# The feed-forward stage's 3-tap convolution: from diagonal matmuls to a scaled ScalarE copy and two VectorE multiply-adds per tile

## The chip, the cores and the metric

The kernel runs on all 8 cores of one Trainium2 chip. Each core computes one element of the batch (2048 tokens) with all weights; the cores exchange nothing. The metric is the device time in microseconds of the slowest core. Each core has TensorE for matmuls (PE in the rows; PEld is its weight load), VectorE (DVE), ScalarE (ACT), GpSimd (POOL), which here only issues the weights' DMAs, and SyncE (SP).

## What is computed

Two layers; each is a token-mixing sub-layer and then a gated feed-forward sub-layer (D_MODEL 1024, D_FF 2816). The change is in the second. From the reference:

```python
def causal_dwconv(x, w, b=None):
    """Depthwise causal conv over positions. x (B,S,C), w (K,C): y[t] = sum_k w[k] x[t-K+1+k]."""
...
        h = rmsnorm(x, norm_ffn_pre[l])
        up = causal_dwconv(h @ w_up[l].astype(dt), ffn_conv_w[l])      # K = 3
        gate, val = jnp.split(up, 2, axis=-1)
        f = (jax.nn.silu(gate) * val) @ w_down[l].astype(dt)
        x = x + rmsnorm(f, norm_ffn_post[l])
```

So every one of the 2 x 2816 channels is convolved over time with its own three weights, between the up projection and the gate.

## The kernel before

The feed-forward stage of a layer (from L812) runs in four quarters of 512 tokens (`for qt`, L819). A quarter begins with the norm and transposes (`prenorm`, L434) that fill `HT`, bf16, channels on partitions. Then comes a loop over 22 tiles j of 128 gate channels and 128 value channels, and then the down projection: 4 token tiles x 2 halves, each 22 accumulating matmuls over the 22 tiles of `ACTT` with `WD`, with `postnorm` (L458) behind. A quarter ends with `AR.pop()`, a barrier of all engines.

A tile has two parts. `up_front(j)` (L828) takes the weight block, brings two columns of history from `FH` into the first two columns of `ug` and `uv` (gate and value; zeros in the quarter 0), builds six 128x128 diagonal matrices `dg` on VectorE out of the identity and the columns of `PV` that hold the convolution's weights, runs 8 + 8 matmuls of 512 columns into two PSUM banks, copies both banks to `ug` and `uv` as bf16 on ScalarE, and saves their last two columns to `FH` on VectorE. `up_tail(j)` (L852) runs the convolution as 3 + 3 matmuls with the diagonals, the moving operand being `ug` or `uv` shifted by 0, 1 and 2 columns, into two more banks; then Silu of the gate on ScalarE, and its product with the value on VectorE into `ACTT`. The loop is software-pipelined by one tile: front(j+1) stands ahead of tail(j) in program order on every engine.

What sets the order: each engine runs its instructions in the order in which they are written, and `Sched` (L27) puts a semaphore wait in front of an instruction for each producer or earlier reader that is not yet known to be done. VectorE and ScalarE also wait for their own earlier results. Buffers: `PSF` has 6 banks of 512 columns, taken in turn (`pf`, L341). `ug`, `uv`, `dg` and the Silu's output `sl` have two buffers each (`Rot`, L372), so tile j+2 reuses those of tile j. Weights stream through a ring of three slots (`RING`, `wblock`, L361): when front(j) takes its block, the load of block j+1 stands issued on GpSimd's queue, and each load waits there until TensorE is done with the block that was in the slot. In quarter 0 the 11 blocks of `WD` are issued on the same queue, one at every second tile (`wd_maybe`, L864). The source is f32, the destination bf16; a ring block and a `WD` block are 128x2048 bf16, 512 KB.

Of the kernel before, what the change touches and what calls it, by code (L numbers as in the profile page):

```python
# [292 lines left out]
def build(n_layers=NL, dbg=()):  # L293
# [11 lines left out]
    S = Sched(nc)  # L305
# [35 lines left out]
    def pf():  # L341
        b = st["pf"] % 6
        st["pf"] += 1
        return PSF[:, b, :], "pf%d" % b
# [38 lines left out]
    def ACT(out, in_, func, r, w, **kw):  # L383
        S.op("act", lambda e: e.activation(out=out, in_=in_, func=func, **kw), r, w)  # L384

    def TT(out, in0, in1, op, r, w):
        S.op("dve", lambda e: e.tensor_tensor(out=out, in0=in0, in1=in1, op=op), r, w)  # L387

    def TS(out, in0, s1, s2, op0, op1, r, w):
        if op1 is None:  # L390
            S.op("dve", lambda e: e.tensor_scalar(out=out, in0=in0, scalar1=s1, scalar2=None, op0=op0), r, w)  # L391
        else:
            S.op("dve", lambda e: e.tensor_scalar(out=out, in0=in0, scalar1=s1, scalar2=s2, op0=op0, op1=op1), r, w)
# [76 lines left out]
    for l in range(n_layers):  # L470
# [348 lines left out]
        for qt in range(4):  # L819
            AR.push()  # L820
            HNv = ACTT[:, 0:8, :].rearrange("p a b -> p (a b)").rearrange("p (t d) -> p t d", d=1024)
            prenorm(l, [qt * 4 + a for a in range(4)], PV_FFNPRE, HT, HNv, lambda i: ["actt%d" % (2 * i), "actt%d" % (2 * i + 1)])
            htr = ["ht%d_0" % kc for kc in range(8)]
            UGR = Rot("ug", [514], BF16)
            UVR = Rot("uv", [514], BF16)
            DGF = Rot("dgf", [6, 128], BF16)
            slR = Rot("sl", [512], F32)
            def up_front(j):  # L828
                W, wr = wblock(l, "up%d" % j)
                ug, ugr = UGR.get()  # L830
                uv, uvr = UVR.get()
                if qt == 0:
                    MEMSET(ug[:, 0:2], 0.0, [ugr + "h"])
                    MEMSET(uv[:, 0:2], 0.0, [uvr + "h"])
                else:
                    CP(ug[:, 0:2], FH[:, j, 0:2], ["fh%d" % j], [ugr + "h"])
                    CP(uv[:, 0:2], FH[:, j, 2:4], ["fh%d" % j], [uvr + "h"])
                dg, dgr = DGF.get()
                for k in range(3):
                    TS(dg[:, k, :], ident_f, PV[:, PV_FGW + j * 3 + k:PV_FGW + j * 3 + k + 1], None, ALU.mult, None, ["cst", "pv"], [dgr + str(k)])  # L840
                    TS(dg[:, 3 + k, :], ident_f, PV[:, PV_FVW + j * 3 + k:PV_FVW + j * 3 + k + 1], None, ALU.mult, None, ["cst", "pv"], [dgr + str(3 + k)])
                pg_, pgr_ = pf()
                MM([(pg_, W[:, kc, 0:128], HT[:, kc, 0:512], kc == 0, kc == 7) for kc in range(8)], htr + [wr], [pgr_])
                pv2, pv2r = pf()
                MM([(pv2, W[:, kc, 128:256], HT[:, kc, 0:512], kc == 0, kc == 7) for kc in range(8)], htr + [wr], [pv2r])
                ACT(ug[:, 2:514], pg_, AF.Copy, [pgr_], [ugr])
                ACT(uv[:, 2:514], pv2, AF.Copy, [pv2r], [uvr])
                CP(FH[:, j, 0:2], ug[:, 512:514], [ugr, ugr + "h"], ["fh%d" % j])
                CP(FH[:, j, 2:4], uv[:, 512:514], [uvr, uvr + "h"], ["fh%d" % j])
                return (j, ug, ugr, uv, uvr, dg, dgr)  # L850

            def up_tail(ctx):  # L852
                j, ug, ugr, uv, uvr, dg, dgr = ctx
                pcg, pcgr = pf()
                MM([(pcg, dg[:, k, :], ug[:, k:k + 512], k == 0, k == 2) for k in range(3)],
                   [dgr + "0", dgr + "1", dgr + "2", ugr, ugr + "h"], [pcgr])
                pcv, pcvr = pf()
                MM([(pcv, dg[:, 3 + k, :], uv[:, k:k + 512], k == 0, k == 2) for k in range(3)],
                   [dgr + "3", dgr + "4", dgr + "5", uvr, uvr + "h"], [pcvr])
                sl_, slr = slR.get()  # L860
                ACT(sl_, pcg, AF.Silu, [pcgr], [slr])
                TT(ACTT[:, j, :], pcv, sl_, ALU.mult, [pcvr, slr], ["actt%d" % j])

            def wd_maybe(j):  # L864
                nonlocal wd_issued
                if qt == 0 and j % 2 == 1 and wd_issued < 11:
                    c = wd_issued
                    o, kc_, n_ = offs["wd%d" % c]
                    S.dma("pool", lambda e, o_=WD[:, 2 * c:2 * c + 2, :].rearrange("p k (a b) -> p (k a) b", b=512),
                          i_=wst_d[l, :, o:o + 2048].rearrange("p (a b) -> p a b", b=512): e.dma_start(out=o_, in_=i_),  # L870
                          "wd", writes=["wd"])
                    wd_issued += 1

            uctx = up_front(0)
            for j in range(NFF):
                wd_maybe(j)
                nctx = up_front(j + 1) if j + 1 < NFF else None
                up_tail(uctx)
# [43 lines left out]
```

How the kernel before makes its waits and increments, by code:

```python
                    def body(eng):  # L130
                        for waits, fn, inc in self.prog[eng_name]:
                            for d, v in waits:
                                eng.wait_ge(sems[d], v)
                            if fn is None:
                                continue
                            ins = fn(eng)
                            if inc is not None:
                                kind, name, n = inc
                                ins.then_inc(sems[name] if kind == "eng" else sems["dma:" + name], n)
```

## Time and profile before

| | |
|---|---|
| Median of 3 runs | 3403.13 us (3402.18 to 3825.11) |
| Profiled execution, slowest core | 3394.3 us (all cores 3382.3 to 3394.3) |
| TensorE busy | 2760.2 us, 12476 matmuls |
| VectorE busy | 1414.1 us, 4445 instructions |
| ScalarE busy | 1030.6 us, 1825 instructions |
| Diagonal builds (L391, 128x128) | 1600, 330.5 us of VectorE, 1056 of them in this stage |
| Matmuls with a moving operand of the arena | 3796, 859.9 us busy |
| Mean granted TensorE clock | 0.90 |

Times in the rows are in us from the span's start, durations in us or, as means, in ns. Matmuls overlap, so the busy time of one (about 380 ns) is more than their distance. The eight quarters of the feed-forward stage lie at about 1043, 1210, 1377 and 1543 us (layer 0) and 2705, 2881, 3053 and 3227 us (layer 1), where each one's first front matmul starts.

### The profile page before, as it was taken

To read this page: it belongs to the slowest core of one execution; us is meant where nothing else is said; L and a number is where in the kernel's file an instruction comes from. 1 tells how busy PE (TensorE), PEld (TensorE's weight loads), DVE (VectorE), ACT (ScalarE), POOL (GpSimd) and SP (SyncE) were. 2 spreads that over 40 slices of the span, in tenths; PEclk is the share of its full clock that TensorE was granted. 3 is DMA by queue.
4 is the path that set the end of the run, shared out by engine and by line. 5 is a ranking of instruction groups with operands and counts; after the bars stand their busy time and mean duration, and the time that the engine had idled before them with its cause. 6 is when DMAs were issued, how large, how long until landed. Compare 5 with 4: busy or idle time off the path is not lost.

```text
span 3394.3 us, 41546 instructions; the slowest of 8 cores (3382.3 to 3394.3 us)
## 1 busy us (share of the span) xinstructions
PE 2760.2 (81%) x12476; PEld 1257.4 (37%) x12724; DVE 1414.1 (42%) x4445; ACT 1030.6 (30%) x1825; POOL 151.2 (4%) x290
## 2 busy tenths in 40 slices
PE   3688796697897979898966879777879796979797
PEld 1333343343343434343432324333324343434343
DVE  3423445424454343434343334553334543434343
ACT  1421322422223232323234132323132332323232
POOL 0000000000001000000000000000000010101010
PEclk9899897798898989898977979888989898989898
DMA  6030333030427552525231204231114292626251
GB/s 177 16 54 13 76 66 70 2 67 1 87 49 125 87 87 50 89 49 94 52 72 21 47 13 92 38 72 35 33 37 81 44 167 58 112 51 106 56 100 44
DMA packets 51274, 219.60 MB, mean 65 GB/s; under 512 B 5104, under 2 KB 5360, under 8 KB 43888
## 3 DMA queue, kind: packets, MB, share of 16 engines
q0 software_dynamic: 41184, 187.71, 31.3%
q1 hardware_dynamic: 9872, 29.21, 2.6%
q8 instruction: 109, 1.79, 0.2%
q14 instruction: 109, 0.89, 0.1%
HBM read 396.21 MB, written 8.39 MB: 119 GB/s over the span
## 4 chain that ended last, share of the span: by engine, by line
PE 71%; DVE 11%; issue 7%; ACT 6%; DMA 3%; DVEq 0%; SPq 0%; ACTq 0%; POOLq 0%
PE PSF L402 70%; ACT arena L384 4%; DVE arena L387 2%; DVE arena L396 2%; DVE arena L391 2%; DMA RING<-wst 1%; PE PSB L406 1%; DVE RS L396 1%; ACT HT L384 1%; DVE arena L411 1%; DMA PVt<-pv 1%; DMA out<-X 1%; DVE SMALL L599 1%; ACT SMALL L410 1%; DVE SMALL L411 0%
## 5 line engine op out<-in xcount | busy, mean ns | idle before, releaser
L402 PE MATMUL PSF<-HT,RING 128*128 128x512 bf16 x6016 | 1418.1, 387 | 72.9 <-ACT arena L384 33.0
L384 ACT ACTIVATE arena<-PSF 128x512 bf16<-128x512 f32 (+2 forms) x1024 | 610.2, 597 | 1533.2 <-PE PSF L402 1236.3
L402 PE MATMUL PSF<-arena 128*128 128x512 bf16 (+2 forms) x3796 | 859.9, 372 | 167.3 <-DVE arena L387 68.8
L402 PEld LDWEIGHTS PSF<-HT,RING 128*128 128x128 bf16 x6144 | 608.3, 99 | 825.9 <-issue 130.3
L387 DVE TENSOR_TENSOR arena<-PSF,arena 128x512 f32<-128x512 f32 (+1 forms) x592 | 403.3, 690 | 679.4 <-PE PSF L402 447.4
L402 PEld LDWEIGHTS PSF<-arena 128*128 128x128 bf16 (+1 forms) x3868 | 368.2, 98 | 614.3 <-issue 189.3
L391 DVE TENSOR_SCALAR arena<-CST,PVt 128x128 bf16<-128x128 f32 x1600 | 330.5, 279 | 68.0 <-PE PSF L402 68.0
L406 PE MATMUL PSB<-IDB,arena 128*128 128x128 bf16 x704 | 94.6, 298 | 300.3 <-DVE arena L391 243.9
L356 POOL DMA_DIRECT2D RING<-wst x264 | 139.5, 529 | 3166.6 <-PE PSF L402 1501.1
L399 DVE COPY FH<-arena 128x2 bf16<-128x2 bf16 x352 | 60.5, 172 | 375.0 <-ACT arena L384 373.8
L402 PE MATMUL PSF<-arena,RING 128*128 128x512 bf16 x752 | 196.0, 380 | 0.8
L406 PEld LDWEIGHTS PSB<-IDB,arena 128*128 128x128 bf16 x704 | 70.3, 134 | 331.5 <-issue 320.7
L387 DVE TENSOR_TENSOR arena<-arena 128x512 f32<-128x512 f32 (+1 forms) x192 | 133.0, 693 | 71.6 <-ACT arena L384 54.7
L402 PE MATMUL PSF<-RING,HT 128*128 128x512 bf16 x492 | 144.4, 455 | 2.6 <-issue 2.1
L410 ACT ACT_TABLE_LOAD x52 | 66.7, 1283 | 174.4 <-DVE SMALL L391 160.1
L384 ACT ACT_TABLE_LOAD x57 | 73.1, 1283 | 138.0 <-DVE arena L387 67.0
L402 PE MATMUL PSF<-RING,arena 128*128 128x512 bf16 x500 | 110.5, 379 | 0.6
L402 PEld LDWEIGHTS PSF<-arena,RING 128*128 128x128 bf16 x768 | 75.6, 99 | 92.6 <-issue 3.5
L384 ACT ACTIVATE arena<-PSF,PVt 128x512 bf16<-128x512 f32 x64 | 40.5, 683 | 217.3 <-PE PSF L402 206.4
L387 DVE TENSOR_TENSOR SMALL<-SMALL 128x1 f32<-128x1 f32 x64 | 10.0, 156 | 216.3 <-ACT arena L384 216.3
L396 DVE SCALAR_TENSOR_TENSOR arena<-PSF,SMALL,GBC 128x512 f32<-128x512 f32 x128 | 95.7, 748 | 7.3 <-DVE SMALL L411 1.4
L387 DVE TENSOR_TENSOR X<-X,arena 128x512 f32<-128x512 f32 x128 | 88.6, 693 | 14.0 <-DVE arena L396 0.9
(49 smaller groups left out, 845.1 us busy)
## 6 DMA issues: line engine op xcount, KB each, us to landing
RING<-wst POOLq DMA_DIRECT2D x192, 512.0 KB, 5.5
RING<-wst POOLq DMA_DIRECT2D x32, 1152.0 KB, 8.3
RING<-wst POOLq DMA_DIRECT2D x24, 1024.0 KB, 7.9
RING<-wst POOLq DMA_DIRECT2D x16, 768.0 KB, 6.4
arena<-wst POOLq DMA_DIRECT2D x22, 512.0 KB, 9.7
X<-x SPq DMA_DIRECT2D x4, 2048.0 KB, 20.6
arena<-rope SPq DMA_DIRECT2D x16, 512.0 KB, 8.5
out<-X SPq DMA_DIRECT2D x4, 2048.0 KB, 7.0
```

What stands on the lines that cost most here:

```text
L356: S.dma("pool", lambda e: e.dma_start(out=RING[:, s, 0:cols].rearrange("p (a b) -> p a b", b=512), in_=wst_d[l, :, o:o + cols].rearrange(" ...
L384: S.op("act", lambda e: e.activation(out=out, in_=in_, func=func, **kw), r, w)
L387: S.op("dve", lambda e: e.tensor_tensor(out=out, in0=in0, in1=in1, op=op), r, w)
L391: S.op("dve", lambda e: e.tensor_scalar(out=out, in0=in0, scalar1=s1, scalar2=None, op0=op0), r, w)
L396: S.op("dve", lambda e: e.scalar_tensor_tensor(out=out, in0=in0, scalar=sc, in1=in1, op0=op0, op1=op1), r, w)
L399: S.op("dve", lambda e: e.tensor_copy(out=out, in_=in_), r, w)
L402: S.pe([(lambda e, o=o, a=a, b=b, s0=s0, s1=s1: e.matmul(o, lhsT=a, rhs=b, start=s0, stop=s1)) for (o, a, b, s0, s1) in specs], r, w)
L406: S.pe([(lambda e, o=o, a=a: e.transpose(out=o, in_=a, identity=IDB[:])) for (o, a) in specs], r, w)
L410: S.op("act", lambda e: e.activation(out=out, in_=in0, func=AF.Sqrt), r, [tag])
L411: S.op("dve", lambda e: e.reciprocal(out=out, in_=out), [tag], w)
L599: S.op("dve", lambda e, o_=SM_[:, 40 + h * 6:46 + h * 6], i_=obank(h): e.bn_stats(out=o_, in_=i_), [obr(h)], ["bst%d" % h])
```

## The change

The diagonals `dg` and the convolution's matmuls go, and with them two PSUM banks per tile. Instead `up_front` has ScalarE read each bank a second time: a copy scaled by the weight of tap 2 (the current position) into a new f32 tile, `ag` or `av` (two buffers each). `up_tail` adds the other two taps on VectorE, in place: `ag = ug[shifted by 1] * w1 + ag`, then `ag = ug[shifted by 0] * w0 + ag`; Silu reads `ag` from SBUF, the same two steps make `av`, and the product is taken from `av` and `sl`. The plain copies to `ug` and `uv` stay, since the shifted taps and `FH` read them. The arena grows from 85 to 88 KB.

```diff
-    AR = Arena(nc, S, 85 * 1024)
+    AR = Arena(nc, S, 88 * 1024)
...
-            DGF = Rot("dgf", [6, 128], BF16)
+            AGR = Rot("ag", [512], F32)
+            AVR = Rot("av", [512], F32)
...
-                dg, dgr = DGF.get()
-                for k in range(3):
-                    TS(dg[:, k, :], ident_f, PV[:, PV_FGW + j * 3 + k:PV_FGW + j * 3 + k + 1], None, ALU.mult, None, ["cst", "pv"], [dgr + str(k)])
-                    TS(dg[:, 3 + k, :], ident_f, PV[:, PV_FVW + j * 3 + k:PV_FVW + j * 3 + k + 1], None, ALU.mult, None, ["cst", "pv"], [dgr + str(3 + k)])
...
                 ACT(ug[:, 2:514], pg_, AF.Copy, [pgr_], [ugr])
                 ACT(uv[:, 2:514], pv2, AF.Copy, [pv2r], [uvr])
+                ag, agr = AGR.get()
+                av, avr = AVR.get()
+                ACT(ag, pg_, AF.Copy, [pgr_, "pv"], [agr], scale=PV[:, PV_FGW + j * 3 + 2:PV_FGW + j * 3 + 3])
+                ACT(av, pv2, AF.Copy, [pv2r, "pv"], [avr], scale=PV[:, PV_FVW + j * 3 + 2:PV_FVW + j * 3 + 3])
...
-                pcg, pcgr = pf()
-                MM([(pcg, dg[:, k, :], ug[:, k:k + 512], k == 0, k == 2) for k in range(3)],
-                   [dgr + "0", dgr + "1", dgr + "2", ugr, ugr + "h"], [pcgr])
...
+                for k in (1, 0):
+                    STT(ag, ug[:, k:k + 512], PV[:, PV_FGW + j * 3 + k:PV_FGW + j * 3 + k + 1], ag, ALU.mult, ALU.add,
+                        [ugr, ugr + "h", agr, "pv"], [agr])
                 sl_, slr = slR.get()
-                ACT(sl_, pcg, AF.Silu, [pcgr], [slr])
-                TT(ACTT[:, j, :], pcv, sl_, ALU.mult, [pcvr, slr], ["actt%d" % j])
+                ACT(sl_, ag, AF.Silu, [agr], [slr])
+                for k in (1, 0):
+                    STT(av, uv[:, k:k + 512], PV[:, PV_FVW + j * 3 + k:PV_FVW + j * 3 + k + 1], av, ALU.mult, ALU.add,
+                        [uvr, uvr + "h", avr, "pv"], [avr])
+                TT(ACTT[:, j, :], av, sl_, ALU.mult, [avr, slr], ["actt%d" % j])
```

VectorE's order in the loop of a later quarter, before: one tile from the history copies (`arena<-FH`, into `ug` and `uv`) to those of the next. All tiles of the loop lie in the tensor `arena`; `s_act`, `s_dve` and `s_pe` are waits for ScalarE, VectorE itself and TensorE.

```order
L399 COPY arena<-FH 128x2 x2
L391 TENSOR_SCALAR arena<-CST,PVt 128x128 x6
L399 COPY FH<-arena 128x2 [waits s_act,s_dve] x2
L387 TENSOR_TENSOR arena<-PSF,arena 128x512 [waits s_pe,s_act]
L399 COPY arena<-FH 128x2 x2
```

And the same place in the changed kernel:

```order
L399 COPY arena<-FH 128x2 x2
L399 COPY FH<-arena 128x2 [waits s_act,s_dve] x2
L396 SCALAR_TENSOR_TENSOR arena<-arena,PVt 128x512
L396 SCALAR_TENSOR_TENSOR arena<-arena,PVt 128x512 [waits s_dve]
L396 SCALAR_TENSOR_TENSOR arena<-arena,PVt 128x512
L396 SCALAR_TENSOR_TENSOR arena<-arena,PVt 128x512 [waits s_dve]
L387 TENSOR_TENSOR arena<-arena 128x512 [waits s_dve,s_act]
L399 COPY arena<-FH 128x2 x2
```

The six builds of tile j+1, which waited for nothing, are gone; behind the copies out of tile j+1 stand the four multiply-adds of tile j, the second of each pair waiting for the first and the product for the last.

ScalarE's order from the norm of the second quarter into its loop, before. `HT<-PSB,PVt` are the norm's last copies, and the long group is the two copies and the Silu of each tile, which all read `PSF`:

```order
L384 ACTIVATE HT<-PSB,PVt 128x512 [waits s_pe] x4
L384 ACTIVATE arena<-PSF 128x512 [waits s_pe] x5
L384 ACTIVATE arena<-PSF 128x512 [waits s_pe,s_act,s_dve] x2
L384 ACTIVATE arena<-PSF 128x512 [waits s_pe]
L384 ACTIVATE arena<-PSF 128x512 [waits s_pe,s_act,s_dve] x58
```

And one tile of the loop in the changed kernel, from the copies of tile j+2 to the Silu of tile j+1 and on:

```order
L384 ACTIVATE arena<-PSF 128x512 [waits s_pe]
L384 ACTIVATE arena<-PSF 128x512 [waits s_pe,s_dve]
L384 ACTIVATE arena<-PSF,PVt 128x512 [waits s_act]
L384 ACTIVATE arena<-PSF,PVt 128x512 [waits s_dve]
L384 ACTIVATE arena<-arena 128x512 [waits s_dve]
L384 ACTIVATE arena<-PSF 128x512 [waits s_pe]
```

The copy to `uv` now waits for VectorE (the value multiply-adds of two tiles before read that buffer), as does the scaled copy to `av` (its product of two tiles before) and the Silu (its gate multiply-adds), which waited for TensorE.

## Rows read from the trace of the kernel before

**Rows 1.** The page's first part: busy us (share of the span) xinstructions.
```profile
PE 2760.2 (81%) x12476; PEld 1257.4 (37%) x12724; DVE 1414.1 (42%) x4445; ACT 1030.6 (30%) x1825; POOL 151.2 (4%) x290
```

**Rows 2.** Chain of waits in order of time, layer 0's second quarter: start us, us, what.
```profile
1288.10 10.74 PE PSF L402 x49
1298.89 10.74 PE PSF L402 x49
...
1317.23 0.70 DVE arena L387
...
1318.07 3.61 PE PSF L402 x16
```

**Rows 3.** Timeline, one tile there: start us, us, engine, line, operation, out<-in, count.
```profile
1301.27 3.61 PE L402 MATMUL PSF<-HT,RING 128*128 128x512 bf16 x16
...
1302.30 0.23 DVE L399 COPY arena<-FH 128x2 bf16<-128x2 bf16 x2
1302.43 1.26 DVE L391 TENSOR_SCALAR arena<-CST,PVt 128x128 bf16<-128x128 f32 x6
...
1304.72 1.46 PE L402 MATMUL PSF<-arena 128*128 128x512 bf16 x6
...
1306.02 3.61 PE L402 MATMUL PSF<-HT,RING 128*128 128x512 bf16 x16
```

**Rows 4.** Timeline of VectorE in a `postnorm`.
```profile
1190.92 0.16 DVE L411 RECIPROCAL SMALL<-SMALL 128x1 f32<-128x1 f32 x1 [0.40 <-ACT SMALL L410]
1191.19 0.75 DVE L396 SCALAR_TENSOR_TENSOR arena<-PSF,SMALL,GBC 128x512 f32<-128x512 f32 x1
1192.04 0.69 DVE L387 TENSOR_TENSOR X<-X,arena 128x512 f32<-128x512 f32 x1
1192.65 0.75 DVE L396 SCALAR_TENSOR_TENSOR arena<-PSF,SMALL,GBC 128x512 f32<-128x512 f32 x1
```

**Rows 5.** Groups by form: line, operation, shapes, count | busy us, mean ns | idle.
```profile
L384 ACT ACTIVATE arena<-PSF 128x512 f32<-128x512 f32 x432 | 257.9, 597 | 501.8 <-PE PSF L402 490.1 <-ACT arena L384 2.0 <-DVE arena L387 1.7
...
L387 DVE TENSOR_TENSOR arena<-arena 128x512 bf16<-128x512 f32 x128 | 88.7, 693 | 65.0 <-ACT arena L384 54.7 <-DVE arena L387 0.5
...
L384 ACT ACTIVATE HT<-PSB,PVt 128x512 bf16<-128x512 bf16 x64 | 44.0, 687 | 94.9 <-PE PSB L406 88.3 <-DMA PVt<-pv 6.6
...
L391 DVE TENSOR_SCALAR arena<-X,SMALL 128x1024 bf16<-128x1024 f32 x64 | 43.5, 748 | 1.3
```

**Rows 6.** Line 396's forms: count: duration ns min/median/max, first and last start us.
```profile
L396 DVE SCALAR_TENSOR_TENSOR arena<-arena x8: 679/680/680, 339.4 to 2514.6; 1x512 f32<-1x512 f32 x8
```

**Rows 7.** Timeline of all engines, start of layer 0's second quarter.
```profile
1210.31 9.07 PE L402 MATMUL PSF<-HT,RING 128*128 128x512 bf16 x31 [1.12 <-DVE arena L391]
...
1220.25 0.18 DVE L399 COPY FH<-arena 128x2 bf16<-128x2 bf16 x1 [1.56 <-ACT arena L384]
```

**Rows 8.** Timeline of TensorE in layer 0's second retention stage; idle time in brackets.
```profile
602.67 0.29 PE L402 MATMUL PSF<-arena 64*128 64x128 bf16 x4 [3.64 <-ACT arena L384]
```

**Rows 9.** Stretches: length, busy us and instructions per engine, PEclk, DMA share, GB/s.
```profile
590.00:603.80 13.80, 7.91 (x47) 3.86 (x46) 5.63 (x22) 6.38 (x11) 0.00 (x0) 1.00 0.33 58
603.80:610.60 6.80, 5.65 (x22) 2.69 (x23) 3.62 (x16) 1.46 (x2) 0.00 (x0) 0.50 0.00 0
2723.00:2768.00 45.00, 44.50 (x203) 19.78 (x206) 20.26 (x100) 16.65 (x28) 7.56 (x15) 1.00 1.01 167
```

**Rows 10.** Layer 0's first quarter: timelines, landing of 1049.31's block, then DMA issues.
```profile
1042.86 9.37 PE L402 MATMUL PSF<-HT,RING 128*128 128x512 bf16 x31 [0.74 <-DVE arena L414]
...
1049.31 0.53 POOL L356 DMA_DIRECT2D RING<-wst  x1 [19.41 <-PE PSF L402]
...
DMA to landing us min/median/max: 6.1/6.1/6.1
...
1151.02 2.32 PE L402 MATMUL PSF<-arena 128*128 128x512 bf16 x10 [1.20 <-DVE arena L387]
...
RING<-wst POOLq DMA_DIRECT2D x20, 512.0 KB, 7.3
arena<-wst POOLq DMA_DIRECT2D x10, 512.0 KB, 9.4
```

More of the change, by code:

```diff
@@ L847, in up_front @@
                 ACT(uv[:, 2:514], pv2, AF.Copy, [pv2r], [uvr])
+                ag, agr = AGR.get()
+                av, avr = AVR.get()
+                ACT(ag, pg_, AF.Copy, [pgr_, "pv"], [agr], scale=PV[:, PV_FGW + j * 3 + 2:PV_FGW + j * 3 + 3])
+                ACT(av, pv2, AF.Copy, [pv2r, "pv"], [avr], scale=PV[:, PV_FVW + j * 3 + 2:PV_FVW + j * 3 + 3])
                 CP(FH[:, j, 0:2], ug[:, 512:514], [ugr, ugr + "h"], ["fh%d" % j])
                 CP(FH[:, j, 2:4], uv[:, 512:514], [uvr, uvr + "h"], ["fh%d" % j])
-                return (j, ug, ugr, uv, uvr, dg, dgr)
+                return (j, ug, ugr, uv, uvr, ag, agr, av, avr)
             def up_tail(ctx):
-                j, ug, ugr, uv, uvr, dg, dgr = ctx
-                pcg, pcgr = pf()
-                MM([(pcg, dg[:, k, :], ug[:, k:k + 512], k == 0, k == 2) for k in range(3)],
-                   [dgr + "0", dgr + "1", dgr + "2", ugr, ugr + "h"], [pcgr])
-                pcv, pcvr = pf()
-                MM([(pcv, dg[:, 3 + k, :], uv[:, k:k + 512], k == 0, k == 2) for k in range(3)],
-                   [dgr + "3", dgr + "4", dgr + "5", uvr, uvr + "h"], [pcvr])
-                sl_, slr = slR.get()
-                ACT(sl_, pcg, AF.Silu, [pcgr], [slr])
-                TT(ACTT[:, j, :], pcv, sl_, ALU.mult, [pcvr, slr], ["actt%d" % j])
+                j, ug, ugr, uv, uvr, ag, agr, av, avr = ctx
+                for k in (1, 0):
+                    STT(ag, ug[:, k:k + 512], PV[:, PV_FGW + j * 3 + k:PV_FGW + j * 3 + k + 1], ag, ALU.mult, ALU.add,
+                        [ugr, ugr + "h", agr, "pv"], [agr])
+                sl_, slr = slR.get()
+                ACT(sl_, ag, AF.Silu, [agr], [slr])
[3 more added lines that the diff above has]
+                TT(ACTT[:, j, :], av, sl_, ALU.mult, [avr, slr], ["actt%d" % j])
             def wd_maybe(j):
```

## The prediction

> **What bounds the kernel now.** I read the page's shares first: TensorE is busy 81% of the span, VectorE 42% [rows 1]. A share over the whole span mixes stages, so the chain of waits comes next, over one quarter of the feed-forward stage: nearly all of it is a string of matmul pieces, 10.74 us for 49 matmuls and hardly a gap between, and only at the quarter's end does it step to VectorE's last multiplication (1317.23), from which the down projection starts at 1318.07 [rows 2]. So in these quarters TensorE sets the pace. The timeline of one tile gives the price: front matmuls start at 1301.27, the six diagonal ones at 1304.72, the next front at 1306.02. That is 3.45 us for 16 matmuls (0.216 each), 1.30 us for 6, and a pitch of 4.75 us per tile [rows 3]. There are 22 tiles in a quarter, 4 quarters in a layer, 2 layers: 176 tiles.
>
> **What is removed.** Six diagonal matmuls per tile: 1.30 us of TensorE, 228 us over 176 tiles. That would be the gain if TensorE stayed the bound at 3.45 us. On VectorE the six diagonal builds go too: spaced 0.20 us, 1.26 us for the row [rows 3].
>
> **What is added on ScalarE.** Per tile two copies scaled by a column of PVt. The nearest row is a copy out of PSUM scaled by such a column, 687 ns; one without takes 597 ns [rows 5]. The tile then costs 2 x 0.60 + 2 x 0.69 + 0.60 for the Silu, about 3.2 us. That is below both pitches, so ScalarE only matters for order: it is in-order and now holds Silu(j) ahead of the copies of j+2.
>
> **What is added on VectorE.** Four multiply-adds per tile. The nearest row is the same operation, 128x512 with a column scalar, at 0.75 us; its other input comes from PSUM there [rows 4]. From below the price is bounded by the all-SBUF one without a column, 680 ns [rows 6], and mixed bf16 and f32 inputs cost a two-tensor operation nothing (693 ns) [rows 5]. I take 0.75. What counts is start to start, and that depends on whether the next instruction waits for this one. The same rows show both: multiply-add to the addition that reads its result 1191.19 to 1192.04, 0.85; addition to an independent instruction 1192.04 to 1192.65, 0.61, that is 0.08 less than its own 0.69. An independent successor of a multiply-add then comes after 0.67. In the new order, one tile on VectorE is: two history copies in and two out. The copy out waits for the copy in (a dependent small pair is 0.27 apart, 1190.92 to 1191.19), independent copies are 0.065 apart (a pair before the diagonal builds takes 1302.30 to 1302.43 [rows 3]), so 0.27 + 0.065 + 0.07 = 0.41 to the first multiply-add. Then 0.85 (second waits for the first), 0.67 (value half, independent), 0.85, 0.85 (the multiplication waits), 0.61 to the next history copy. Sum 4.24 us per tile.
>
> So **VectorE becomes the bound at 4.24 us**, in place of TensorE's 4.75: of the 1.30 us removed, 0.79 goes into TensorE's new waiting. I checked that VectorE is not held up in turn. With the first multiply-add of tile j at 0, the value multiply-adds end at 3.12 (2.37 + 0.75); only then may ScalarE overwrite that uv buffer (two buffers, tile j+2): about 3.2 to 3.8, and VectorE's copy out of uv is due at 4.16. The Silu's input is ready at 1.6 and its output needed at 3.22. The margin on uv is 0.2 to 0.3 us; if ScalarE came later than that, the copy out would wait, and the multiply-adds of j+1 behind it. TensorE's fronts then run ahead until the six banks (three tiles) are full, and each waits about 0.8 us.
>
> **One quarter, start and end.** In the second quarter the second copy out of tile 1 starts at 1220.25 [rows 7]; up to there the change alters nothing that is late (the two scaled copies lie in ScalarE's idle time, the table load for the Silu before it is needed). First multiply-add 1220.32; 21 pitches of 4.24 are 89.04; tile 21 has no history copies of a next tile before it, -0.41; from its first multiply-add to the down projection 0.85 + 0.67 + 0.85 + 0.85 + 0.69 + 0.15 (multiplication's end to matmul) = 4.06. Down projection at 1313.0, before 1318.07: 5.1 us earlier. But TensorE ends its last front about four tiles before that, and stands still some 15 us. What a long pause costs is in the rows: behind a pause of 3.64 us that ends at 602.67 [rows 8] the granted clock is 0.50, that is 1.2 GHz [rows 9]; and at a quarter's start, also after a pause, 31 matmuls take 9.07 and 9.37 us [rows 7, 10] where 2.4 GHz gives 31 x 0.216 and the last one's end, 6.9. So 2.2 to 2.5, say 2.4 us, which the down projection now pays and did not before. Net 2.7 us per quarter, in six quarters 16 us.
>
> **The first quarter of each layer** also loads the down weights: 20 ring blocks and 10 down blocks of 512 KB [rows 10], three per two tiles. In the same quarter of layer 1, where blocks queue, the DMA engines are busy 1.01 and move 167 GB/s [rows 9]: 0.524 MB / 167 GB/s = 3.14 us a block, 4.7 us a tile. So this quarter cannot go faster than it does. The block issued at 1049.31 is tile 3's and lands 6.1 later, 1055.4 [rows 10]; tile 21's comes 18 ring blocks and 9 down blocks behind it, 27 x 3.14, at 1140.2; front 3.45, ScalarE's copies and the copy out 0.9, tail of tile 20 3.83, tail of tile 21 4.06: down projection at 1152.4, before 1151.02. A loss of 1.4, because two VectorE tails now follow the last block instead of 12 matmuls; with the 2.4 of the slow clock 3.8 us, twice 7.6.
>
> **Sum.** -16 + 7.6 = -8.4 us on the profiled 3394.3 us; the median of the runs is 3403.13, 8.8 above that span. Forecast 3403.1 - 8.4 = 3394.7, **3395 us**. Each 0.1 us of VectorE's pitch is worth 0.1 x 22 x 6 = 13 us.
>
> **Rivals.**
> (A) The multiply-adds are much cheaper than 0.75 and TensorE stays the bound. A single-input operation does 128x1024 f32 in the same 0.75 us [rows 5], so VectorE can go twice as fast on some forms; against it, every two-tensor row of this size is at 0.68 to 0.75. At 0.75 - 0.27 = 0.48 VectorE needs 3.2 a tile and TensorE's 3.45 is the pitch: 20 x 1.30 = 26 us less a quarter, with 2.7 back for the longer tail and 2.4 for the clock 21: 3403 - 126 + 8 = 3285. Chance of this, and of any price under 0.62 that leaves VectorE the bound but below 3335 us: 0.07.
> The Trainium skill, "VectorE: DVE Perf Modes", section on the TRN2 errata, tabulates SBUF-to-SBUF work at 58 cycles plus one per element, 594 ns here; an estimate from that page is a pitch of 3.62 and about 3403 - 98 + 8 = 3313. The 680 ns row contradicts it.
> (B) The DMA engines don't hold the first quarters. For: the share is the time that packets took, and three blocks per two tiles of 4.75 us are 166 GB/s, so the 167 may be no more than what was asked for. Against: the share stays over 1 for 45 us, and blocks take 7.3 and 9.4 us to land where the first of the quarter takes 6.1 [rows 10], so they queue. Then those quarters gain too, about 7.2 (set-to-zero in place of copies in saves 0.1 a tile) less 2.4, twice: 3403 - 16 - 9.6 = 3377. Chance 0.15.
> (C) Slower: TensorE's clock falls inside the loop. It now stops once per tile, for 0.8 us of 4.24. For: the pause of 3.64 us was followed by 1.2 GHz [rows 8, 9]. Against: up to 603.8 us, that pause within it, TensorE was busy 7.9 of 13.8 us and the granted clock was still 1.00 [rows 9]; the new loop has 3.45 of 4.24. It decides as soon as the fronts need over 4.24 us, that is when 23% of the matmuls run at 0.43 instead of 0.216. With half of them slow the pitch is 5.1; against 4.75 that is 22 x 0.4 = 9 us a quarter, and with the longer tail 13, in all eight 105: 3508 us; all slow, 16 x 0.43 = 6.9, over 3700. Chance 0.05.
> The Trainium skill, "TensorE: Matmul & The Clock Gate", section "A second HAM failure mode: psum-queue depth-cycling", says that short TensorE pauses between groups that cycle through PSUM banks make the clock swing between its two levels; by that rule it is (C).
> (D) The multiply-adds or their hand-overs cost more: with no overlap between independent instructions 0.85 and 0.80 replace 0.67 and 0.61, pitch 4.6, +50 us on the forecast, 3445; at 4.75 3462, and beyond that the first quarters follow. Chance 0.13, a quarter of it beyond 2%.
> My forecast itself has 0.60.
>
> **Range.** The lower bound of the multiply-add (0.68) takes 0.28 off the pitch, -37 us: 3358. The upper one is part of (D). 3360 to 3430 holds the forecast, (B) and half of (D); left out are (A), (C) and the rest of (D), 0.18. A comparison of this kernel can tell about 2% from no change (68 us, below 3335 or above 3471): faster 0.07 (A), slower 0.08 (C and a part of D), within 0.85.
>
> **What would show it.** Right: in a later quarter, fronts of 16 matmuls 4.2 to 4.3 us apart with a pause of 0.8 us released by ScalarE; VectorE without idle time, multiply-adds of 0.75; the chain in VectorE instead of TensorE; the down projection's first matmuls at clock 0.50; in the first quarters a pitch of 4.7 with TensorE waiting for ring blocks. Wrong: VectorE idle before the copies out (the uv buffer), a multiply-add far from 0.75, a granted clock of 0.50 inside the loop, or first quarters as fast as the others.

## The result, and the profile after

The changed kernel takes 3454.53 us (median of five runs; the kernel before 3403.13 beside it). The ratio is 1.0147, with a 95% interval of 1.0129 to 1.0165: slower by 1.5%, which is under 2% but clear of no change, and 24 us above the upper end of the forecast range. Comparisons here and below use executions in which neither die (cores 0 to 3, 4 to 7) ran at a lowered clock; of e2, e5 and e6 there was only one, and the rows of e4 are from core 2, on the die that kept its clock.

The page of the kernel after: its span, its first part, the chain that ended last by engine, and the group of the multiply-adds (line, engine, operation, shapes, count | busy us, mean ns | idle before and its releaser).

```profile
span 3448.8 us, 38898 instructions; the slowest of 8 cores (3428.0 to 3448.8 us)
...
PE 2598.8 (75%) x11668; PEld 1154.9 (33%) x11668; DVE 1705.5 (49%) x4093; ACT 1223.6 (35%) x2177; POOL 151.3 (4%) x290
...
PE 51%; DVE 25%; issue 10%; DMA 7%; ACT 6%; DVEq 1%; SPq 0%; ACTq 0%; POOLq 0%
...
L396 DVE SCALAR_TENSOR_TENSOR arena<-arena,PVt 128x512 f32<-128x512 bf16 x704 | 512.3, 748 | 38.8 <-DVE arena L396 2.3
```

The same chain on the page of the kernel before:

```profile
PE 71%; DVE 11%; issue 7%; ACT 6%; DMA 3%; DVEq 0%; SPq 0%; ACTq 0%; POOLq 0%
```

Against [rows 1] TensorE lost 161 us of busy time and VectorE gained 291. A quarter of the chain now lies on VectorE, where it was a ninth. The multiply-add costs 748 ns, as forecast.

One tile on VectorE in layer 0's second quarter (timeline: start us, us, engine, line, operation, out<-in, count, and in brackets the idle time before it and its releaser; neighbours of one kind are one row):

```profile
1289.73 2.27 DVE L396 SCALAR_TENSOR_TENSOR arena<-arena,PVt 128x512 f32<-128x512 bf16 x3
1292.17 0.69 DVE L387 TENSOR_TENSOR arena<-arena 128x512 bf16<-128x512 f32 x1 [0.17 <-DVE arena L396]
1292.78 0.23 DVE L399 COPY arena<-FH 128x2 bf16<-128x2 bf16 x2
1293.12 0.47 DVE L399 COPY FH<-arena 128x2 bf16<-128x2 bf16 x2
1293.47 2.27 DVE L396 SCALAR_TENSOR_TENSOR arena<-arena,PVt 128x512 f32<-128x512 bf16 x3
1296.19 0.75 DVE L396 SCALAR_TENSOR_TENSOR arena<-arena,PVt 128x512 f32<-128x512 bf16 x1 [0.46 <-DVE arena L396]
1297.12 0.69 DVE L387 TENSOR_TENSOR arena<-arena 128x512 bf16<-128x512 f32 x1 [0.17 <-DVE arena L396]
```

From the first copy in (1292.78) to the first multiply-add (1293.47) it is 0.69 us, where the prediction has 0.41. TensorE, same quarter:

```profile
1307.65 3.61 PE L402 MATMUL PSF<-HT,RING 128*128 128x512 bf16 x16 [0.98 <-ACT arena L384]
1312.24 3.61 PE L402 MATMUL PSF<-HT,RING 128*128 128x512 bf16 x16 [0.98 <-ACT arena L384]
1334.54 10.80 PE L402 MATMUL PSF<-arena 128*128 128x512 bf16 x37 [18.68 <-DVE arena L387]
```

Fronts are 4.59 us apart, against 4.75 before [rows 3] and the forecast 4.24, and TensorE stands still 18.68 us ahead of the down projection. The first quarter of layer 0 (TensorE, then GpSimd's DMA issues):

```profile
1066.27 8.75 PE L402 MATMUL PSF<-HT,RING 128*128 128x512 bf16 x32 [3.85 <-DMA RING<-wst]
...
1147.47 5.30 PE L402 MATMUL PSF<-HT,RING 128*128 128x512 bf16 x16 [4.01 <-DMA RING<-wst]
1162.01 3.57 PE L402 MATMUL PSF<-arena 128*128 128x512 bf16 x8 [9.24 <-DVE arena L387]
```

```profile
1072.40 0.53 POOL L356 DMA_DIRECT2D RING<-wst  x1 [8.91 <-PE PSF L402]
```

Windows (length, busy us and count for PE, PEld, DVE, ACT, POOL; then granted clock, DMA share, GB/s): the first quarter's loop, a later one's, the start of a down projection.

```profile
1052.00:1145.00 93.00, 74.44 (x300) 30.16 (x298) 72.41 (x167) 55.46 (x95) 14.96 (x29) 0.91 1.00 153
...
1233.00:1313.00 80.00, 67.36 (x304) 28.69 (x303) 68.83 (x155) 50.91 (x88) 9.63 (x19) 1.00 0.76 127
...
1334.80:1339.00 4.20, 4.20 (x11) 1.47 (x10) 0.00 (x0) 0.00 (x0) 0.00 (x0) 0.50 0.00 0
```

Where the time went, from the two traces: a stage runs from its first front matmul to the down projection's first matmul, the down projection from there to the last addition into X.

| part | forecast, us | measured, us |
|---|---|---|
| six later quarters, loop and tail | -5.1 each | +3.2 each (648.5 to 667.9 in all) |
| two first quarters, loop and tail | +1.4 each | +12.0 and +9.0 |
| eight down projections | +2.4 each | +2.0 each (345.8 to 362.1 in all) |
| sum | -8.4 | +56.7; the spans differ by 54.5 |

These are the slowest core's. Over the eight cores of the same two executions the later quarters differ little (667.2 to 669.1 us in all, 647.2 to 649.3 before), but the first ones spread: 112.6 to 120.2 us in layer 0 and 112.5 to 119.3 in layer 1, where the kernel before has 108.1 to 109.7. So the +12.0 and +9.0 are near the upper end, and a difference of a few us in one core's first quarter shows nothing by itself.

### The profile page after: what moved, and what is told of

Read it like the earlier page. It is cut to its first block, busy times and chain, and to the rows that moved or that the text cites. A ratio compares the mean times of both kernels' runs of the same rounds, so it can differ in the third digit from the quotient of the medians.

```text
span 3448.8 us, 38898 instructions; the slowest of 8 cores (3428.0 to 3448.8 us)
## 1 busy us (share of the span) xinstructions
PE 2598.8 (75%) x11668; PEld 1154.9 (33%) x11668; DVE 1705.5 (49%) x4093; ACT 1223.6 (35%) x2177; POOL 151.3 (4%) x290
## 4 chain that ended last, share of the span: by engine, by line
PE 51%; DVE 25%; issue 10%; DMA 7%; ACT 6%; DVEq 1%; SPq 0%; ACTq 0%; POOLq 0%
PE PSF L402 50%; DVE arena L396 13%; DMA RING<-wst 4%; ACT arena L384 4%; DVE arena L387 3%; DVE arena L391 2%; PE PSB L406 1%; DVE FH L399 1%; DMA arena<-rope 1%; DVE RS L396 1%; DVE arena L399 1%; DVEq L133 1%; ACT HT L384 1%; DVE arena L411 1%; DMA PVt<-pv 1%
## 5 line engine op out<-in xcount | busy, mean ns | idle before, releaser
L402 PE MATMUL PSF<-HT,RING 128*128 128x512 bf16 x6144 | 1434.7, 390 | 178.2 <-ACT arena L384 104.1
L384 ACT ACTIVATE arena<-PSF 128x512 bf16<-128x512 f32 (+2 forms) x848 | 502.5, 594 | 1161.9 <-PE PSF L402 1060.7
L402 PE MATMUL PSF<-arena 128*128 128x512 bf16 (+2 forms) x2812 | 622.7, 375 | 279.7 <-DVE arena L387 191.6
L387 DVE TENSOR_TENSOR arena<-PSF,arena 128x512 f32<-128x512 f32 (+1 forms) x416 | 280.7, 689 | 600.2 <-PE PSF L402 437.2
L396 DVE SCALAR_TENSOR_TENSOR arena<-arena,PVt 128x512 f32<-128x512 bf16 x704 | 512.3, 748 | 38.8 <-DVE arena L396 2.3
L402 PEld LDWEIGHTS PSF<-arena 128*128 128x128 bf16 (+1 forms) x2812 | 268.8, 100 | 616.0 <-issue 325.9
L384 ACT ACTIVATE arena<-PSF,PVt 128x512 f32<-128x512 f32 (+1 forms) x416 | 262.8, 686 | 216.3 <-PE PSF L402 216.2
L387 DVE TENSOR_TENSOR arena<-arena 128x512 bf16<-128x512 f32 (+1 forms) x368 | 254.9, 693 | 106.3 <-ACT arena L384 59.2
L384 ACT ACTIVATE arena<-arena 128x512 f32<-128x512 f32 x176 | 110.9, 630 | 228.5 <-DVE arena L396 228.4
L391 DVE TENSOR_SCALAR arena<-CST,PVt 128x128 bf16<-128x128 f32 x544 | 109.1, 282 | 66.9 <-PE PSF L402 66.9
L402 PEld LDWEIGHTS PSF<-arena,RING 128*128 128x128 bf16 x768 | 75.5, 98 | 92.1 <-issue 2.9
```

Source lines behind the costliest of these rows:

```text
L396: S.op("dve", lambda e: e.scalar_tensor_tensor(out=out, in0=in0, scalar=sc, in1=in1, op0=op0, op1=op1), r, w)
```

## The experiments

Three causes were put to the test: V, VectorE's pitch is its own sum and the copies were under-priced; D, the weight blocks' supply holds the first quarters; W, the down projection's extra time is the clock after the pause. Each edit is on the changed kernel unless said otherwise.

**e1_names: the two history halves get names of their own.** In the kernel both copies out write the one resource `fh%d` and both copies in read it. The program sets waits by names, so the gate's copy out waits for the value's copy in, and the value's copy out for the gate's, though they touch different columns.

```diff
-CP(uv[:, 0:2], FH[:, j, 2:4], ["fh%d" % j], [uvr + "h"])
+CP(uv[:, 0:2], FH[:, j, 2:4], ["fhv%d" % j], [uvr + "h"])
...
-CP(FH[:, j, 0:2], ug[:, 512:514], [ugr, ugr + "h"], ["fh%d" % j])
-CP(FH[:, j, 2:4], uv[:, 512:514], [uvr, uvr + "h"], ["fh%d" % j])
+CP(FH[:, j, 0:2], ug[:, 512:514], [ugr, ugr + "h"], ["fhg%d" % j])
+CP(FH[:, j, 2:4], uv[:, 512:514], [uvr, uvr + "h"], ["fhv%d" % j])
```

> The changed kernel with the history copies of gate and value under names of their own (fhg, fhv), so that the copy out of uv no longer waits for the copy out of ug, nor that one for the value's copy in. Theory V (VectorE's own row of work sets the pitch of 4.59 us; the two copies out cost 0.28 more than I put, because both write one name): the copy out of uv follows 0.17 behind that of ug instead of 0.28, and that one 0.27 behind the first copy in instead of the second; pitch 4.59 to about 4.42, a later quarter 3.5 us shorter, some 22 us in all, 3432 us. Theory S (ScalarE, which must wait for the value multiply-adds before it may overwrite uv, holds VectorE): the pitch stays at 4.55 to 4.6 and VectorE shows idle time released by ScalarE instead, 3450 to 3455.

Measured: ratio to the kernel before 1.0063 (1.0017 to 1.0110). VectorE's timeline:

```profile
1291.70 0.69 DVE L387 TENSOR_TENSOR arena<-arena 128x512 bf16<-128x512 f32 x1 [0.17 <-DVE arena L396]
...
1296.12 0.69 DVE L387 TENSOR_TENSOR arena<-arena 128x512 bf16<-128x512 f32 x1 [0.17 <-DVE arena L396]
1296.73 0.23 DVE L399 COPY arena<-FH 128x2 bf16<-128x2 bf16 x2
1296.99 0.34 DVE L399 COPY FH<-arena 128x2 bf16<-128x2 bf16 x2
1297.24 3.12 DVE L396 SCALAR_TENSOR_TENSOR arena<-arena,PVt 128x512 f32<-128x512 bf16 x4
```

First copy in to first multiply-add is 0.51, and one multiplication follows another after 4.42 us (1291.70 to 1296.12). The six later quarters take 648.3 us, the time they had before the change. So the false chain cost 0.17 us a tile: V holds and S does not. The profiled run took 3426.66 us, where 3432 was expected.

**e5_onecopy: gate and value in one tile, one copy in and one out.**

```diff
-UGR = Rot("ug", [514], BF16)
-UVR = Rot("uv", [514], BF16)
+UPR = Rot("up", [2, 514], BF16)
...
-CP(FH[:, j, 0:2], ug[:, 512:514], [ugr, ugr + "h"], ["fh%d" % j])
-CP(FH[:, j, 2:4], uv[:, 512:514], [uvr, uvr + "h"], ["fh%d" % j])
+CP(FH[:, j, :].rearrange("p (a b) -> p a b", b=2), u2[:, :, 512:514], [ugr, ugr + "h", uvr, uvr + "h"], ["fh%d" % j])
```

> Gate and value share one tile, so one history copy in and one out in place of two each. Theory V (the pitch is the sum of VectorE's own instructions and hand-overs, and the error was in the copies): copies cost 0.27 + 0.08 = 0.35 us per tile in place of 0.69, pitch 4.59 - 0.34 = 4.25, later quarters 104 to 105 us from first front to down projection, time about 3410. Rival S (ScalarE and the two buffers of ug and uv hold VectorE up): the one copy out now waits for both of ScalarE's copies, so the pitch stays at 4.4 or more and idle time released by ScalarE appears ahead of that copy.

Measured: 3391.05 us in the profiled run. Timeline of VectorE:

```profile
1270.39 0.69 DVE L387 TENSOR_TENSOR arena<-arena 128x512 bf16<-128x512 f32 x1 [0.17 <-DVE arena L396]
1271.00 0.16 DVE L399 COPY arena<-FH 128x4 bf16<-128x4 bf16 x1
1271.27 0.17 DVE L399 COPY FH<-arena 128x4 bf16<-128x4 bf16 x1
1271.34 3.12 DVE L396 SCALAR_TENSOR_TENSOR arena<-arena,PVt 128x512 f32<-128x512 bf16 x4
1274.64 0.69 DVE L387 TENSOR_TENSOR arena<-arena 128x512 bf16<-128x512 f32 x1 [0.17 <-DVE arena L396]
```

The copies take 0.34, the pitch is 4.25 (1270.39 to 1274.64), the later quarters 103.7 to 104.3 us. VectorE shows no idle time released by ScalarE ahead of the copy out, although it now waits for both of ScalarE's copies. V holds, ScalarE and its buffers are out. The time came out 19 us lower than expected. Against the changed kernel's profiled run (3450.29) the later quarters give 43 us, the down projections 5 (357.5 in all) and the first quarters 10, where I had foreseen nothing; 9 of those are in layer 0 (111.4 us, 120.2 in the changed kernel). By the spread over cores above, that much can be a matter of which core was slowest.

**e2_fewwd: fewer down-weight blocks beside the loop.** Ten of layer 1's eleven blocks are left out, the rest of the tile is set to zero ahead of the loop, and the output lacks their part.

```diff
+        if l == 1:
+            MEMSET(WD[:, 2:NFF, :], 0.0, ["wd"])
-                if qt == 0 and j % 2 == 1 and wd_issued < 11:
+                if qt == 0 and j % 2 == 1 and wd_issued < (11 if l == 0 else 1):
```

> The changed kernel with 10 of the 11 down-weight blocks left out in layer 1 alone (its WD is set to zero instead, ahead of the norm, which makes that stretch longer but not the loop). Layer 0 is the control in the same run. Theory D (the first quarters are 120 and 118 us from first front to down projection because the DMA engines and the ring of three slots can't feed the fronts while the down weights load): layer 0's first quarter stays at 118 to 121, layer 1's falls to that of the others or a little below, 108 to 111, with no wait of TensorE for ring blocks, pitch 4.46. Rival (the first quarters are slow because of VectorE or the clock): layer 1's first quarter stays over 116.

Measured, layer 1's first quarter on TensorE:

```profile
2746.46 11.92 PE L402 MATMUL PSF<-HT,RING 128*128 128x512 bf16 x48 [0.74 <-DVE arena L414]
2759.91 31.64 PE L402 MATMUL PSF<-HT,RING 128*128 128x512 bf16 x144 [1.53 <-DMA RING<-wst]
2792.40 3.61 PE L402 MATMUL PSF<-HT,RING 128*128 128x512 bf16 x16 [0.84 <-ACT arena L384]
2796.86 3.40 PE L402 MATMUL PSF<-HT,RING 128*128 128x512 bf16 x15 [0.85 <-ACT arena L384]
...
2854.23 5.95 PE L402 MATMUL PSF<-arena 128*128 128x512 bf16 x17 [18.07 <-DVE arena L387]
```

2746.46 to 2854.23 is 107.8 us (118.1 in the changed kernel), with VectorE's pitch of 4.46 (set-to-zero in place of copies in), while layer 0's first quarter, untouched, still has waits for blocks and takes 113.9, less than the 118 to 121 expected of it but within the spread over cores. On the eight cores layer 1's takes 107.8 to 111.6, below the 112.5 to 119.3 of the changed kernel, with one wait of 1.53 us for a block left in the slowest core (at 2759.91). So the blocks hold it. The whole time, 3451.34, says nothing here, since setting the tile to zero delays the quarter's start.

**e6_ring6: is it the rate, or the queue?** An up block fills 2048 of a ring slot's 4608 columns. Two now share a slot.

```diff
+        if name.startswith("up"):
+            place.append((s, c * (SLOTC // 2), ["ring%d%s" % (s, "ab"[c])], "ring%d%s" % (s, "ab"[c])))
+            half += 1
...
-            out=RING[:, s, 0:cols].rearrange("p (a b) -> p a b", b=512),
+            out=RING[:, s, c0:c0 + cols].rearrange("p (a b) -> p a b", b=512),
```

> An up block fills only 2048 of a slot's 4608 columns; here each ring slot holds two of them, six half slots in all. Theory H (the first quarters are late because a three-slot ring is freed by TensorE and leaves holes in the DMA queue): blocks for tiles 3 to 5 are issued before the loop, landings are 3.1 to 3.2 us apart while the queue is full, no jump in the pitch, first quarters 107 to 109 us (120.2 and 118.1 in the changed kernel), later quarters as they were, 111 to 112, time 22 us below the changed kernel, about 3432. Rival R (the DMA engines give no more than some 153 GB/s when eight cores ask, whatever is queued): landings 3.4 to 3.5 us apart with a full queue, jumps of the pitch in the second half of the quarter, first quarters 110 to 116, time 3440 to 3450.

Measured: windows (columns as above) and TensorE's last front and down projection.

```profile
1042.00:1136.00 94.00, 82.18 (x368) 35.40 (x366) 70.30 (x167) 57.57 (x99) 13.71 (x26) 0.96 1.03 171
```

```profile
1132.66 3.61 PE L422 MATMUL PSF<-HT,RING 128*128 128x512 bf16 x16 [0.85 <-ACT arena L404]
1154.46 5.72 PE L422 MATMUL PSF<-arena 128*128 128x512 bf16 x15 [18.18 <-DVE arena L407]
```

The DMA engines move 171 GB/s at a share of 1.03, in place of 153 at 1.00: 3.07 us for a block of 0.524 MB, not 3.43. TensorE waits for ScalarE instead of blocks, the first quarters take 109.4 and 108.7 us, the later ones 110.4 to 111.9. On the eight cores they take 109.2 to 109.4 and 108.5 to 108.7, so the spread is gone too. H holds: the blocks were late because GpSimd could not issue them. The two stages gain 20 us in the slowest core. The whole time, 3442.21 in one run, missed the 3432 expected: it is 8 us below the changed kernel's profiled run. The down projections took 3.6 us more, and everything outside the rows of the table 9.4 more (2189.8 us; over the cores of this execution 2172.5 to 2189.8). So the gain shows in the stages and not yet in the whole time.

**e3_warm: matmuls in the pause.** Extra matmuls into an unused bank, ahead of the down projection.

```diff
+            pw, pwr = pf()
+            nw = 30 if qt == 0 else 72
+            MM([(pw, HT[:, 0, 0:128], HT[:, i % 8, 0:512], i == 0, i == nw - 1) for i in range(nw)], htr, [pwr])
             tmpR = {"junk": AR.alloc([512], BF16), "t": Rot("pnt", [512], F32, 2)}
```

> The changed kernel with 72 more matmuls (30 in a first quarter) into a spare PSUM bank behind a quarter's last front, in TensorE's pause before the down projection. Theory W (the pause lets the clock fall to 1.2 GHz and the down projection pays about 2 us for it): the down projection starts at clock 1.00, from its first matmul to the last update of X 43.2 us instead of 44.5 to 46.5, in all 14 to 18 us less, about 3438 us. Rival (the down projection is longer for another reason, or the added matmuls hold something up): 3450 us or more.

Measured: ratio 1.0063 (1.0029 to 1.0096).

```profile
1316.86 15.70 PE L402 MATMUL PSF<-HT 128*128 128x512 bf16 x72 [0.87 <-ACT arena L384]
1334.58 10.74 PE L402 MATMUL PSF<-arena 128*128 128x512 bf16 x49 [2.02 <-DVE arena L387]
```

The down projection starts when it did, but 49 matmuls now take 10.74 us, as before the change [rows 2], where 37 took 10.80. Seven of the eight down projections take 43.2 to 43.5 us, as before; the eighth, behind a pause of 3.32 us, takes 44.73. The profiled run took 3435.95 us, near the 3438 expected. W holds.

**e7_cures: e5, e6 and e3 together** (62 extra matmuls in later quarters).

> The changed kernel with one copy in and out, six half slots and the extra matmuls in the pause (30 in first quarters, 62 in later ones). If the three causes are all there is and add up: -43 us (copies, six quarters), -21 (ring), -10 (copies in the first quarters), -14 (clock of the down projection): 3454 - 88 = 3366, ratio to before about 0.989; pitch 4.25, down projection 43.2 us at clock 1.00. Rival: with a shorter pitch the DMA engines hold the first quarters again (110 us or more) or VectorE waits for ScalarE, and no more than half of it is left: 3400 to 3410, no faster than before.

Measured: ratio 0.9912 (0.9889 to 0.9934), median 3373.14. The stages add up to 830.9 us (906.3 in the changed kernel), the down projections to 354.5 (362.1). The copies and the ring add up as expected. The warm part only half: the pause ahead of the down projection is 2.80 us here,

```profile
1310.52 9.75 PE L422 MATMUL PSF<-arena 128*128 128x512 bf16 x38 [2.80 <-DVE arena L407]
```

and behind it the clock was 0.50 in this quarter and 1.00 two quarters later (down projections of 44.56 and 43.18 us).

**e4_half: the gate on TensorE, the value on VectorE.** This asks for the balance of the two engines.

```diff
-AGR = Rot("ag", [512], F32)
+DGF = Rot("dgf", [3, 128], BF16)
...
-for k in (1, 0):
-    STT(ag, ug[:, k:k + 512], PV[:, PV_FGW + j * 3 + k:PV_FGW + j * 3 + k + 1], ag, ALU.mult, ALU.add,
-        [ugr, ugr + "h", agr, "pv"], [agr])
+pcg, pcgr = pf()
+MM([(pcg, dg[:, k, :], ug[:, k:k + 512], k == 0, k == 2) for k in range(3)],
+   [dgr + "0", dgr + "1", dgr + "2", ugr, ugr + "h"], [pcgr])
```

> Half the change: the gate's convolution stays on TensorE with three diagonals (and Silu reads PSUM), the value's goes to the scaled copy and two multiply-adds. TensorE then has 19 matmuls a tile, 4.10 us; VectorE two multiply-adds, three builds, copies and the product, about 3.4. Theory V (each engine's row of work sets the pitch): pitch 4.10, TensorE the bound again, later quarters 94 to 96 us instead of 108 before and 111 after, down projection warm or nearly so; first quarters 110 to 118, held by the DMAs. In all 3320 to 3350 us, faster than both. Rival H (it is the hand-over between ScalarE and VectorE through SBUF that costs, not the amount of VectorE's work): pitch above 4.5, 3400 us or more.

Measured: ratio 0.9819 (0.9741 to 0.9898). TensorE in a later and in the first quarter:

```profile
1261.71 0.81 PE L402 MATMUL PSF<-arena 128*128 128x512 bf16 x3
1262.36 3.61 PE L402 MATMUL PSF<-HT,RING 128*128 128x512 bf16 x16
1265.82 0.81 PE L402 MATMUL PSF<-arena 128*128 128x512 bf16 x3
```

```profile
1072.99 0.81 PE L402 MATMUL PSF<-arena 128*128 128x512 bf16 x3
1075.54 3.61 PE L402 MATMUL PSF<-HT,RING 128*128 128x512 bf16 x16 [1.74 <-DMA RING<-wst]
```

TensorE has no gap in later quarters: 3.45 + 0.65 = 4.10 us a tile, 96 to 98 us a quarter. The first quarters wait for blocks and take 111.6 and 110.1. V holds and H does not. The whole time, 3349.88 and 3356.17 us, came out at and just above the upper end of the 3320 to 3350 expected: the later quarters took 2 us more each than forecast, and the down projections stayed as in the changed kernel (362.2 us in all).

**e8_half_cures: e4 with the cures** of e5, e6 and 16 extra matmuls.

> Gate on TensorE by diagonal matmuls as before, value by one scaled copy and two multiply-adds, with one copy in and out, six half slots and 16 extra matmuls in the pause. If TensorE is the bound there (3.45 + 0.65 = 4.10 a tile): later quarters stay at 97 us, first quarters fall from 111 to 98 to 100, the down projection to 43.2 us: 3350 - 24 - 15 = 3311, ratio to before about 0.973. Rival: the first quarters stay at 107 or more, since three blocks in two tiles of 4.10 us are 192 GB/s: about 3330, ratio 0.979.

Measured: ratio 0.9753 (0.9731 to 0.9775), median 3316.84. All quarters, first ones too, take 96.4 to 97.9 us, so the rival's 107 or more did not come; all down projections take 43.18:

```profile
1455.54 9.66 PE L422 MATMUL PSF<-arena 128*128 128x512 bf16 x44 [1.30 <-DVE arena L407]
```

**e9_alternate: the gate on TensorE in every second tile only**, an edit on e8's kernel.

```diff
-                dg, dgr = DGF.get()
-                for k in range(3):
+                dg, dgr = DGF.get() if j % 2 else AGR.get()
+                for k in range(3 if j % 2 else 0):
```

> As e8_half_cures, but the gate goes to TensorE (three diagonal matmuls) only in every second tile; in the others gate and value both go by a scaled copy and two multiply-adds. Theory (the pitch is the larger of the two engines' own sums): TensorE 3.45 + 0.65 / 2 = 3.78 a tile, VectorE 4.24 in one tile and 3.18 in the next, 3.71 on average, so the pitch is 3.78 (7.55 in two tiles), later quarters 97.5 - 21 x 0.32 = 90.8 us, time 3317 - 56 = 3261, ratio to before about 0.958. In the first quarters 24 blocks of 3.17 us and the pitch come out even, so some microseconds may be lost there. Rival: the engines wait for each other in turn, since VectorE takes longer than a pitch in every second tile; pitch 4.0 to 4.1 and the time no better than 3300.

Measured: ratio 0.9686 (0.9658 to 0.9714), the profiled run 3294.87, 34 us above what was expected. The pitch alternates between 4.24 and 3.32 (first multiply-add to first multiply-add), together 7.56 where TensorE needs 7.55, so the balance is right:

```profile
1399.55 1.60 DVE L416 SCALAR_TENSOR_TENSOR arena<-arena,PVt 128x512 f32<-128x512 bf16 x2
...
1402.87 3.12 DVE L416 SCALAR_TENSOR_TENSOR arena<-arena,PVt 128x512 f32<-128x512 bf16 x4
...
1407.11 1.60 DVE L416 SCALAR_TENSOR_TENSOR arena<-arena,PVt 128x512 f32<-128x512 bf16 x2
```

What is missing: first quarters 99.6 and 99.2 us (waits for blocks return near their end), 17 us; seven of eight down projections 44.87 in place of 43.18, 12 us; later quarters 92.1 in place of 90.8, 8 us. TensorE and windows around a down projection's start:

```profile
1447.15 13.07 PE L422 MATMUL PSF<-arena 128*128 128x512 bf16 x51 [2.40 <-DVE arena L407]
```

```profile
1440.00:1447.10 7.10, 4.05 (x18) 1.79 (x19) 6.23 (x12) 2.09 (x4) 0.00 (x0) 1.00 0.00 0
1447.10:1449.00 1.90, 1.85 (x6) 0.71 (x7) 0.00 (x0) 0.00 (x0) 0.00 (x0) 0.70 0.00 0
1449.00:1451.00 2.00, 2.00 (x6) 0.73 (x5) 0.00 (x0) 0.00 (x0) 0.00 (x0) 0.50 0.00 0
```

The clock is 1.00 up to the end of the pause of 2.40 us and falls when matmuls run again; after e8's 1.30 it doesn't fall. It is the fastest version here, 3.1% below the kernel before.

**e10_before_cures: the kernel before, with e5's copies and e6's ring.**

> The kernel before, its convolution on TensorE unchanged, with one history copy in and out and six half slots. Theory: in it TensorE sets the pace in all quarters at 4.75 us, so VectorE's chain of copies and the holes of the ring cost it nothing: pitch 4.75, first quarters 108 us as the others, time within 5 us of 3401, ratio 1.000. Rival: the DMA engines or the copies held it too, first quarters or pitch get shorter, time 10 to 20 us less, ratio 0.994 to 0.997.

Measured: ratio 0.9997 (0.9984 to 1.0010).

```profile
1083.10 3.62 PE L422 MATMUL PSF<-HT,RING 128*128 128x512 bf16 x16
1086.55 1.46 PE L422 MATMUL PSF<-arena 128*128 128x512 bf16 x6
1087.85 3.62 PE L422 MATMUL PSF<-HT,RING 128*128 128x512 bf16 x16
```

The pitch is 4.75 in the first quarter too, which takes 108.2 us. The false chain and the thin queue were there before, and cost nothing under TensorE's 4.75.

## Why the prediction was wrong, point by point

**The bound moved as forecast.** TensorE's fronts stayed at 3.45 us, VectorE became the bound, TensorE waits for ScalarE's release of the banks once per tile, and the chain lies on multiply-adds (45.9% of it from 1210 to 1340 us). ScalarE did not hold VectorE up, as the prediction had checked (e1, e5).

**VectorE's prices were right.** 748 ns a multiply-add; four of them end 3.12 us after the first starts (0.85 + 0.67 + 0.85 + 0.75), the sum that the prediction had. The table in the Trainium skill, "VectorE: DVE Perf Modes", section on the TRN2 errata, gives 594 ns for such a size, and the section says itself that its row for VectorE comes out too low; the trace's 748 ns agrees with that remark.

**The step that failed first: "0.27 + 0.065 + 0.07 = 0.41 to the first multiply-add".** It took the two copies out as independent of each other, and the first of them as waiting for the first copy in alone. The program orders by names, and the names are the same, so the first copy out waits for the second copy in and the second copy out for the first: 0.69. VectorE's order, which stands ahead of the prediction, has `s_dve` on both copies out. Besides, the multiplication waits for VectorE and for ScalarE, two waits one behind the other: 0.17 us of idle time ahead of it where the sum has 0.10. (ScalarE's Silu is long done there: it ends at 1291.20, the multiplication starts at 1292.17.) 4.24 + 0.28 + 0.07 = 4.59, the measured pitch. e1 takes out 0.17; e5 takes out 0.35 and lands on the forecast 4.25, by another route than the sum. With 0.35 over 21 pitches, 7.4 us, most of the 8.3 us by which a later quarter missed is told; some of the rest are multiply-adds that started 0.35 us late (the row at 1296.19).

**The step that failed second: "18 ring blocks and 9 down blocks behind it, 27 x 3.14".** The price of a block was right when blocks are queued (3.07 in e6). But 27 of them back to back suppose that GpSimd can always issue, and its issue waits for TensorE to free one of three slots (8.91 us ahead of 1072.40). At 4.75 us a tile three blocks are wanted in 9.5 us, 3.17 each, and a full queue gives one in 3.07; at VectorE's 4.46 one is wanted every 2.97. With three slots waits begin, and a late block delays the front, which delays the slot, which delays a later issue: 153 GB/s, 3.43 a block. The last front started at 1147.47, where the forecast had its block at 1140.2, and its 16 matmuls spanned 5.30 us in place of 3.61. "So this quarter cannot go faster than it does" was wrong in the same way: it is a matter of the slots. With six half slots more blocks lie loaded or queued ahead of need, and the first quarters took 103.4 us in e7 and 97.6 in e8, without waits at a pitch of 4.10 in e8; with three slots and the same pitch (e4) they took 111.6 and 110.1.

**The down projection was right:** 2.4 forecast, 2.0 measured, shown by e3.

**The rivals.** (D) had the pitch, 4.6, and with 3445 the nearest time, but by a wrong mechanism: independent multiply-adds do overlap at 0.67. I gave it 0.13, because I asked only whether the hardware overlaps them, not whether the program lets them. (A): the price refutes it. (B) is wrong for the changed kernel, as e2 shows: blocks do hold its first quarters. But its conclusion, that those quarters can gain too, came true with six half slots (103.4 us in e7, 97.6 in e8, 108.2 before). (C): in later quarters the granted clock is 1.00 with TensorE busy 67.36 of 80 us, so its pauses of 0.98 us cost no clock there. The swing that the Trainium skill, "TensorE: Matmul & The Clock Gate", section "A second HAM failure mode: psum-queue depth-cycling", describes did not show in this loop. In the first quarter the clock was 0.91, but behind waits for blocks of up to 4.01 us.

**The range** ended at 3430, since it held only half of (D) and no loss in the first quarters beyond 1.4 us each. Both came together: six times 8.3, and 10.6 + 7.6, that is 68 us, less 3 for the down projections.

## What to carry to other kernels

When work moves from one engine to another and that one becomes the bound, every small instruction on it becomes part of the pitch: list its real waits as the program sets them (names, not data), since four tiny copies in a chain in place of two were worth 43 us here (the later quarters, 667.9 to 624.5 in e5) and nothing before (e10). A rate read from queued transfers holds only as long as the issuer can keep them queued: ask who frees the buffer. And the pitch of a balanced split (e8, e9) is the larger of two engines' sums, so work out both before moving all of it.

## What was not expected of the hardware

A DMA share of 1.00 went with 153 GB/s in the changed kernel and a share of 1.03 with 171 in e6: the share alone doesn't tell that the engines give all they can.

TensorE's clock fell from 1.00 to 0.50 (2.4 to 1.2 GHz) only after matmuls had started again behind a pause of 2.40 us (e9), not in it. In the changed kernel's pause of 18.68 us it fell while TensorE stood still (0.59 on average from 1316.0 to 1334.5). The length of a pause alone did not decide: behind 2.80 us the clock was 0.50 in one quarter and 1.00 in another (e7), and behind 2.18 us one down projection of e9 took 43.18 us and another 44.87.

Five times in the six later quarters a dependent multiply-add starts 0.35 us late, with the one ahead of it long done. They are the same five of the 704 on all eight cores, and the same five in e1 and e3; in e5, which has fewer instructions on VectorE, it is one other. So they go with a place in the program and not with the moment. No run here tells why; it stays open.
